# Zero products, casts ahead of the gather and the scaling of the rows in the router of a decoder trunk

### What is the reference?

```python
def nsa_mixer(h, ...):
    ...
    s_cmp = jnp.einsum('bsghd,bngd->bghsn', q_cmp, k_cmp) * scale
    p_cmp = masked_softmax(s_cmp, m_cmp)
    ...
def moe_swiglu(h, router_w, wg, wu, wd):
    logits = (h @ router_w).astype(jnp.float32)
    top_val, top_idx = lax.top_k(logits, TOP_K)
    w = jax.nn.softmax(top_val, axis=-1)
    gate = jnp.sum(jax.nn.one_hot(top_idx, N_EXPERTS, dtype=jnp.float32) * w[..., None], axis=-2)
    out = jnp.zeros_like(h)
    for e in range(N_EXPERTS):
        out = out + gate[..., e:e + 1] * swiglu(h, wg[e], wu[e], wd[e])
    return out
...
        h = rmsnorm(x, norm_g[layer, 2])
        x = x + moe_swiglu(h, router_w[i], moe_w_gate[i], moe_w_up[i], moe_w_down[i])
    return rmsnorm(x, final_g)
```

### What does the change do?

In the compressed scores seven zero products are put between the groups, behind a wait on `pv_done`. In the router four zero products are put between the logits, the group behind them shrinks from 11 to 8, the next from 5 to 4, and the 7 behind the gather go. VectorE's reciprocal of the norms (`root`) moves behind `member`. Two parts of the first gate weights are cast by ScalarE and one low half is formed by VectorE before the gathered rows are split. The scaling of the rows moves from GpSimd to VectorE, one half ahead of step 1 and one ahead of step 2 of the first expert; the rest of the routing moves one step back each.

```diff
 # GpSimd
-            pool.wait_ge(rstd_ready, 7)
-            for tt in range(TT):
-                step(pool.tensor_scalar(h[:, tt, :], xs[:, tt, :], rstd[:, tt:tt + 1], None, ALU.mult))
-                step(pool.tensor_tensor(h[:, tt, :], h[:, tt, :], moe_g[:, :], ALU.mult))
+            pool.wait_ge(tokens_ready, TT)
             pool.dma_start(token_rows.rearrange("(t p) d -> p t d", p=P), h[:, :, :]).then_inc(rows_stored, 16)
...
 # TensorE, cmp_scores
                 bank_free(dve_turn_full, dve_turn_done)
+                pe.wait_ge(pv_done, t.value(pv_full))
...
+                            if hd == 1:
+                                keep_going(6, 1)
+                        if (tt, p) != (1, 1):
+                            keep_going(6, 1)
...
 # TensorE, router
             logits(2)
+            keep_going(7, 2)
             pe.wait_ge(rT_ready[0], 2)
             logits(4)
+            keep_going(7, 2)
             pe.wait_ge(rT_ready[1], 2)
             logits(6).then_inc(dve_turn_full, 1)
             t.next(dve_turn_full)
-            keep_going(7, 11)
+            keep_going(7, 8)
             pe.wait_ge(members_ready, t.next(members_ready))
...
-            keep_going(4, 5)
+            keep_going(4, 4)
             pe.wait_ge(first_sel_ready, 1)
...
-            keep_going(4, 7)
...
 # ScalarE
-                    high_e(slots["g", s])
+                    high_e(slots["g", s], range(2 if first_ and s == 0 else 0, PARTS))
...
+            high_e(FIRST_SLOTS["g", 0], range(2))
             for q in range(PARTS):
                 sc_.wait_ge(first_full, q + 1)
...
 # VectorE
-            root()
             ve.wait_ge(dve_turn_full, t.next(dve_turn_full))
...
             ve.tensor_tensor(member[:, :, :], hot[:, 0], hot[:, 1], ALU.add).then_inc(members_ready, 1)
+            root()
...
+            def scale_tokens(tt):
+
+                ve.wait_ge(gains_loaded, 16 * 2)
+                ve.scalar_tensor_tensor(h[:, tt, :], xs[:, tt, :], rstd[:, tt:tt + 1], moe_g[:, :], ALU.mult, ALU.mult).then_inc(tokens_ready, 1)
...
-                    if first_ and s == 2:
+                    if first_ and s in (1, 2):
+                        scale_tokens(s - 1)
+                    if first_ and s == 3:
                         rest_of_routing()
-                    if first_ and s == 3:
+                    if first_ and s == 4:
                         pair_rows()
-                    low_e(slots["g", s])
+                    low_e(slots["g", s], range(1 if first_ and s == 0 else 0, PARTS))
...
+            low_e(FIRST_SLOTS["g", 0], range(1))
             for q in range(PARTS):
                 ve.wait_ge(first_hi_ready, q + 1)
```

More of the change, by code:

```diff
@@ L327, in build @@
         selT_full, selT_ready = sem("selT_full"), sem("selT_ready")
+        tokens_ready = sem("tokens_ready")
         rows_stored, row_of_full, row_of_ready, rows_landed = (sem("rows_stored"), sem("row_of_full"), sem("row_of_ready"),
```

### What did one profiled run look like?

How to read it: one execution, slowest core, us unless ns; L and a number is a source line. 1 busy time by engine, 2 the same in 40 slices (tenths; PEclk the granted TensorE clock), 3 DMA queues, 4 the chain that set the end, 5 groups by cost and what they waited for, 6 DMA issues and landing times.

```text
span 1558.5 us, 21328 instructions
## 1 busy us (share of the span) xinstructions
PE 1521.4 (98%) x7535; PEld 1251.3 (80%) x7535; DVE 1230.1 (79%) x1357; ACT 1083.8 (70%) x1328; POOL 70.5 (5%) x80
## 2 busy tenths in 40 slices
PE   7999999999999999999999999999999999999997
PEld 6878788888887877888888888888888888887885
DVE  4656555556446748999999999999999999999997
ACT  5555644445354558878888888888878878887886
POOL 4100000000000011000000000000000000000130
PEclk9999999999999999999999999999999999999999
DMA  9801654687430347999999999999999999999980
GB/s 352 302 1 33 212 188 162 201 298 233 162 109 1 138 160 283 372 390 375 384 378 375 386 370 366 388 379 373 389 376 362 389 376 373 384 374 369 391 340 27
DMA packets 202857, 448.95 MB, mean 288 GB/s; under 512 B 6298, under 2 KB 37108, under 8 KB 202740
## 3 DMA queue, kind: packets, MB, share of 16 engines
q1 hardware_dynamic: 197232, 432.22, 75.9%
q0 software_dynamic: 3280, 15.73, 2.6%
q10 hardware_dynamic: 2292, 0.28, 0.1%
HBM read 442.45 MB, written 9.96 MB: 290 GB/s over the span
## 4 chain that ended last, share of the span: by engine, by line
PE 91%; ACT 3%; DMA 3%; DVE 2%; issue 1%; ACTq 0%; POOLq 0%; DVEq 0%
PE ps L1344 18%; PE ps L1339 18%; PE ps L1341 18%; PE ps L743 7%; PE ps L746 7%; PE ps L751 7%; PE ps L911 2%; DMA h<-token_rows,row_of 2%; PE ps L1367 1%; PE ps L874 1%; PE ps L850 1%; PE ps L1133 1%; PE ps L713 1%; ACT hT L1527 0%; PE ps L919 0%
## 5 line engine op out<-in xcount | busy, mean ns | idle before, releaser
L2519 DVE TENSOR_TENSOR w_lo<-ring,w_hi 128x1024 fp32r<-128x1024 f32 x672 | 810.8, 1223 | 58.0 <-ACT w_hi L1849 18.9
L1849 ACT ACTIVATE w_hi<-ring 128x1024 fp32r<-128x1024 f32 x672 | 711.5, 1061 | 175.4 <-PE ps L1344 175.3
L1339 PE MATMUL ps<-w_hi,x_hi 128*128 128x512 f32 x896 | 354.5, 396 | 0.2 <-ACT w_hi L1849 0.2
L1341 PE MATMUL ps<-w_hi,x_lo 128*128 128x512 f32 x896 | 349.4, 390 | 0.0
L1344 PE MATMUL ps<-w_lo,x_hi 128*128 128x512 f32 x896 | 276.7, 390 | 0.1
L1943 DVE TENSOR_TENSOR f_w_lo<-ring,f_w_hi 128x1024 fp32r<-128x1024 f32 (+1 forms) x139 | 169.5, 1227 | 116.0 <-ACT f_w_hi L1472 115.6
L1472 ACT ACTIVATE f_w_hi<-ring 128x1024 fp32r<-128x1024 f32 (+1 forms) x139 | 145.2, 1053 | 117.1 <-PE ps L751 116.9
L1344 PEld LDWEIGHTS ps<-w_lo,x_hi 128*128 128x128 f32 x896 | 168.1, 188 | 36.4 <-DVE w_lo L2519 1.0
L1339 PEld LDWEIGHTS ps<-w_hi,x_hi 128*128 128x128 f32 x896 | 168.4, 188 | 34.1 <-DVE x_lo L2569 0.7
L1341 PEld LDWEIGHTS ps<-w_hi,x_lo 128*128 128x128 f32 x896 | 168.6, 188 | 32.9
L743 PE MATMUL ps<-f_w_hi,hT_hi 128*128 128x512 f32 (+2 forms) x448 | 173.0, 388 | 1.3 <-ACT f_w_hi L1472 1.1
(11 more groups left out here) (308 smaller groups left out, 1258.6 us busy)
## 6 DMA issues: line engine op xcount, KB each, us to landing
ring<-in_moe_w_gate SPq DMA_DIRECT2D x56, 2048.0 KB, 9.7
ring<-in_moe_w_up SPq DMA_DIRECT2D x56, 2048.0 KB, 10.1
ring<-in_moe_w_down SPq DMA_DIRECT2D x56, 2048.0 KB, 9.6
ring<-in_ffn_w_gate SPq DMA_DIRECT2D x11, 1024.0 KB, 5.4
ring<-in_ffn_w_up SPq DMA_DIRECT2D x11, 1024.0 KB, 7.9
ring<-in_ffn_w_down SPq DMA_DIRECT2D x11, 1024.0 KB, 5.0
ring<-in_w_in_ab SPq DMA_DIRECT2D x4, 2048.0 KB, 19.5
ring<-in_w_in_c SPq DMA_DIRECT2D x4, 2048.0 KB, 14.0
```

The costliest lines, as they stand in the source:

```text
L1339: pe.matmul(ps[:, bnk, :], hi, w_h, start=first_ and (bnk != part.open), stop=False, skip_group_check=True)
L1341: pe.matmul(ps[:, bnk, :], lo, w_h, start=False, stop=False, skip_group_check=True)
L1849: sc_.activation(w_hi[:, high_e.k % STAGES, :], raw(slot, q), ACT.Copy).then_inc(hi_ready, 1)
L2519: ve.tensor_tensor(w_lo[:, st, :], raw(slot, q), w_hi[:, st, :].bitcast(F32), ALU.subtract).then_inc(lo_ready, 1)
```

### How long did it take before?

| | |
|---|---|
| time, median of 3 runs | 1560.99 us (1558.25 to 1561.1) |
| the profiled execution's own time / its span | 1560.12 us / 1558.5 us |
| PE busy | 1521.4 us (98%) |
| DVE busy / ACT busy / POOL busy | 1230.1 (79%) / 1083.8 (70%) / 70.5 us (5%) |
| chain that ended last | PE 91%, ACT 3%, DMA 3%, DVE 2% |
| cast to `w_hi` (ACT L1849) | 672 times, mean 1061 ns |
| `w_lo` (DVE L2519) | 672 times, mean 1223 ns |

### What was predicted before the run?

TensorE was taken to bound both stretches, so router gains reach the end whole. The terms 1.0 + 2.6 + 1.5 - 1.0 = 4.1 us gave 1556.9 us; with the router's clock at 0.6 to hold, 1557.3 us, range 1554.5 to 1561.2.

### Did it help?

The changed kernel takes 1552.94 us (median of 5 runs, 1552.84 to 1554.58) against 1560.49 us (median of 5 runs of the kernel before, 1558.01 to 1561.1). The profiled execution took 1552.94 us, with a span of 1551.3 us.

What follows compares the result with a forecast made beforehand.

Steps and rivals of the forecast that it cites:

- the two stretches of low clock: TensorE's granted clock falls to half from about 473 to 480 us (compressed scores) and 575.6 to 582.4 us (router).
- The zero products between the compressed scores: Compressed scores: seven zero products cost 1.7 us; if they hold the clock 1.0 us is gained, if not 1.7 lost.
- The router's zero products: Router logits: at full clock, four zero products between and eight more end at 580.1, gaining 2.6 us; otherwise 0.9 lost.
- The casts ahead: First weight product, behind the gather: it waits until 589.8 us; casting ahead gains 1.5 us, VectorE's second low half setting pace.
- VectorE's scaling at step 1: Between `e_act` and a low half TensorE soon needs: about 1.2 us of work, of which 1.0 is exposed.
- The one at step 2: VectorE's scaling at step 2 of the first expert: the down products cover it.
- GpSimd's work was on no chain: Scaling of the rows, moved off GpSimd: its work there was on no chain, so the sum has no term for it.
- the chance that the router's clock falls: Router: the clock was put at about 0.6 to hold; if it falls all the same, this part loses 0.9 us.

### Why was the prediction too small?

The main cause of the 7.5 us is the one that the prediction named, and it is worth more than it said: TensorE's clock no longer falls to half behind the compressed scores and in the router. With the old zero products put back into the changed kernel it took 1556.75 us, so by the medians they are worth 3.8 of the 7.5 us. Six executions do not fix that number (the ratios to the kernel before, 0.9969 and 0.9955, have intervals that overlap), but the kernel before gives the same one: over 52 of its executions the median was 1560.24 us, over the seven with a mean granted clock of 0.998 or 0.999 it was 1556.54. All five timed runs of the changed kernel have 0.998 or 0.999; the profiled run of the kernel before has 0.993. The rest, some 3.6 us, comes from the casts ahead and from VectorE's choice and selection of the experts, which no longer run beside GpSimd, less the scaling that VectorE now does.

Two steps of the prediction failed. It gave the two stretches of low clock 3.6 us where the traces show 5.1. Some 1.0 us of the difference are the zero products', above all because one between small products was charged with the 0.24 us that it costs in a row; the other 0.5 us come from VectorE's quicker choice of the experts, which had no term. And it called GpSimd's work free, which it is not once the router is faster.

**The zero products between the compressed scores: right mechanism, term too small.** The prediction gave them 1.0 us, 2.7 us of low clock less 1.7 us for seven zero products at 0.24 us. Between small products one costs 0.13 us (seven made the stretch 0.91 us longer). The likely reason is that the products around it take longer to load their weights than to run, and that the zero product's columns run meanwhile: from 470 to 472 us the weight loads fill 1.90 of the 2.00 us. The gain was 1.85 us at the first logits. Alone, they brought 1557.45 us against 1560.18 (ratio 0.9978 to 0.9999).

**The router's zero products: right, term too small.** The prediction gave 2.6 us up to the product with `member`, which needs each token's experts; the traces show 3.3 us (the lead grows from 1.85 to 5.13). The prediction let the logits end where they did; at full clock and with four zero products between they end 0.65 us earlier. The four cost 0.68 us and not 0.96: with them taken out, VectorE's first look at the logits begins 4.78 us after the first of them instead of 5.46. Of the 3.3 us only 2.8 are the zero products' own, as the kernel before with nothing but them changed shows. The other 0.5 us had no term: VectorE's reciprocal, which waits for ScalarE, no longer stands ahead of the choice of the experts, and GpSimd no longer slows that choice. The prediction also set the chance that the clock holds at 0.6. In the traces with zero products between the logits it never fell before the gather, in four of four; without them it fell in three of four. When the four were taken out of the changed kernel it fell for 3.4 us, which moved the gather by 0.7 us; the median rose by 1.6 us, which is within the scatter. What they save depends on how long a fall would have been. The Trainium skill, "TensorE: Matmul & The Clock Gate", section "What's actually happening", says that the gate passes half or all of the clock, by how busy TensorE has been. The traces agree on the two levels, with 0.50 or 1.00 in every stretch away from an edge.

**The casts ahead: right, 1.5 us forecast, 1.9 measured.** The lead grows from 5.51 to 7.43 us from the gather to the second pair of low products. Without the casts the changed kernel took 1555.78 us, and step 1 came 1.95 us later in the trace.

**VectorE's scaling at step 1: right, 1.0 us forecast, 0.9 measured.** VectorE's part of the scaling takes 1.28 us between `e_act` and the first low half of step 1. The one at step 2 opened no wait of TensorE.

**"GpSimd's work was on no chain": this step failed.** It was on none as long as the router was slow. In the kernel before, GpSimd's last product ended at 589.24 us and the first low half began at 589.70, just behind it. Only small operations were slowed by it: the comparison that marks each token's experts (`hot`) took 0.35 us instead of 0.19, on no chain, and the selection 0.98 us instead of 0.60. The quicker selection and one zero product fewer are a further 0.4 us of the gain, for which the prediction had no term. Bring the router forward and leave GpSimd where it is, and they meet. With only the router's zero products changed, one low half took 3.26 us instead of 1.22, TensorE stood idle for 2.04 us, its clock fell behind that, and the kernel took 1561.64 us, 0.12% slower than before (interval 0.02 to 0.23%). With all of the change but the scaling left on GpSimd, a low half took 3.43 us, TensorE stood idle for 1.45 us without a fall of the clock, step 1 came 2.1 us later, and the time was 1553.85 us. So moving the scaling is not a cost of 1.0 us with nothing in return: in the traces it brings 2.1 us ahead of step 1 and gives 0.9 back in it. In the whole time that is 0.9 us by the medians, within the scatter. Most of the gain reaches the experts even without it, so the router's zero products do not need the moved scaling alone; which of the other parts (the casts ahead, the later reciprocal, the seven zero products that went) softens the collision is open, as no run adds them one by one. The Trainium skill, "SBUF — State Buffer", section "Who interferes with whom", says that a VectorE instruction with two inputs in SBUF contends with a GpSimd instruction that reads SBUF, and that one of them waits for the whole of the other. Beside GpSimd's TENSOR_TENSOR the trace agrees (3.43 us, ending 1.1 us after it). Beside its TENSOR_SCALAR it does not: low halves that ran under one took 1.22 and 1.23 us.

**What adds up.** By the two traces: 1.85 + 3.3 + 0.4 + 1.9 - 0.9 = 6.5 us, and 0.7 us from shorter waits for rows fetched by DMA (1.9 us against 2.5) and from the rest. These waits were between 1.5 and 4.4 us in the other traces, so they are not counted as the change's. Of the 6.5 us the zero products have 4.6 (1.85 and 2.8), more than the 3.8 of the medians: the profiled execution of the kernel before, with a mean clock of 0.993, had longer falls than most (41 of 52 had 0.994 or more). With the 0.7 us it comes to the 7.2 us of the spans; the medians say 7.5. The first four of these terms were forecast at 1.0, 2.6, 0 and 1.5, and the scaling at -1.0. The middle value was then set 0.4 us slower for the chance that the router's clock falls, where the prediction's own numbers (a chance of 0.4, 2.6 us gained or 0.9 lost) ask for 1.4. Every error of size was to the same side, so the measured time fell below the whole range.

**What stays open.** The kernels with the old zero products differ in how long the clock falls (3.4, 6.8 and 10.2 us behind the scores). From one trace for each kernel no share of the two stretches in the 3.8 us can be given. No run tells either why the clock falls in some executions and not in others: behind the scores the traces have TensorE busy for 2.00 of 2.00 us before it falls.

### What carries over to other kernels?

A zero product that keeps the clock up should be priced where it stands: between small products that wait for their weights it cost 0.13 us, in a row 0.24 us. An engine that is on no chain today can be on one as soon as the chain beside it gets shorter, so look at what ran just before the operations that are brought forward; here GpSimd's product had ended 0.46 us before the first low half. And a part of a change is not to be judged only by itself: the router's zero products alone made the kernel slower, by bringing VectorE's low halves under GpSimd's work, and are in the fastest kernel together with the other parts. Last, read the clock of many executions and not of one: a fall that one trace shows is longer, shorter or absent in the next.

### What did the runs show of the hardware?

- The granted clock fell behind small products in each of the three traced executions without zero products between the compressed scores, and in none of the five with them. The stretches at 0.50 lasted 3.4, 6.8 or 10.2 us, for the same code in different executions. Of 52 timed executions of the kernel before, seven had a mean clock of 0.998 or 0.999, so it does not always fall.
- An idle time of TensorE of 2.04 us, just after seven zero products and four full ones, was followed by a fall of the clock for 3.4 us. Idle times of 1.45, 1.75 and 1.78 us in three other kernels were not.
- Some VectorE operations that began under GpSimd's TENSOR_TENSOR of 128x1024 ended only after it was over: a low half took 3.43 and 3.26 us instead of 1.22, the two selections 2.62 us instead of 0.60. The operations that form `x_lo`, with one input in PSUM, took 0.61 us for two under it as elsewhere. A low half that was already running when GpSimd's began kept its 1.2 us; GpSimd's then took 2.82 us instead of 2.36.
- GpSimd's TENSOR_SCALAR left the low halves at 1.22 us, but slowed smaller operations: the two selections beside it took 0.82 and 1.10 us, `hot` 0.63 instead of 0.19.
